# Expert weights streamed in twelve 1 MB chunks instead of six 2 MB chunks

### Which function is being tuned?

```python
def expert_block(args):                     # for every expert e
    xb, e = args
    gate, up = jnp.split(xb @ w_gate_up[e] + b_gate_up[e], 2, axis=-1)   # w_gate_up[e]: 1024 x 2048
    gate = jnp.minimum(gate, SWIGLU_LIMIT)
    up = jnp.clip(up, -SWIGLU_LIMIT, SWIGLU_LIMIT)
    act = gate * jax.nn.sigmoid(SWIGLU_ALPHA * gate) * (up + 1.0)
    return act @ w_down[e] + b_down[e]      # w_down[e]: 1024 x 1024
```

### Which lines change?

A chunk becomes 1 MB, and there are twelve places in the same SBUF. A chunk of gate and up weights is 128 rows, one 8 KB row on each partition. A chunk of down weights is 256 rows, two 4 KB rows on each partition, written with the two rows as an axis of their own in the access patterns. TensorE waits for and releases chunks at every k of gate and up, and at every second k of down. The gather takes unstrided columns, and the turn of `h` strides by 2 where it strode by 4.

```diff
-GU, DN = 4, 2
-CHUNKS = GU + DN
-SLOT = 4 * D
+CHUNKS = KD + KD // 2
...
         def chunk_slot(k):
-            return k if k < 2 else 2 + (k - 1) % 4
+            return k if k < 4 else 4 + (k - 2) % 8
 
         def chunk_view(k):
             n = chunk_slot(k)
-            return weights_at[:, n * SLOT:(n + 1) * SLOT]
+            return weights_at[:, n * 2048:(n + 1) * 2048]
...
             def chunk_dyn(e, k):
                 s = chunk_slot(k)
-                if k < GU:
-                    src = I["w_gate_up"][0, bass.ds(e, 1), k * 2 * P:(k + 1) * 2 * P, :].rearrange("e (p j) c -> p (e j c)", p=P)
+                if k < KD:
+                    src = I["w_gate_up"][0, bass.ds(e, 1), k * P:(k + 1) * P, :].rearrange("e p c -> p (e c)")
+                    dst = chunk_view(k)
                 else:
-                    src = I["w_down"][0, bass.ds(e, 1), (k - GU) * 4 * P:(k - GU + 1) * 4 * P, :].rearrange("e (p j) c -> p (e j c)", p=P)
-                sp.dma_start(chunk_view(k), src).then_inc(s_chunk_in[s], 16)
+                    r = (k - KD) * 2 * P
+                    src = I["w_down"][0, bass.ds(e, 1), r:r + 2 * P, :].rearrange("e (p j) c -> p (e j) c", p=P)
+                    dst = chunk_view(k).rearrange("p (j c) -> p j c", j=2)
+                sp.dma_start(dst, src).then_inc(s_chunk_in[s], 16)
...
             for k in range(CHUNKS):
-                if k < 2:
+                if k < 4:
                     sp.wait_ge(s_mixed, 2 * (CH + HPG))
                     taken(sp, "svct", 1)
                 else:
-                    sp.wait_ge(s_job, last_job[{3: 17, 4: 18, 5: 19, 2: 20}[chunk_slot(k)]])
+                    sp.wait_ge(s_job, last_job[{6: 17, 8: 18, 10: 19, 4: 20}[chunk_slot(k) // 2 * 2]])
                 chunk(0, k)
...
                     if k == CHUNKS - 1:
                         sp.wait_ge(s_y, n33 + 1)
-                    elif k == GU - 1:
+                    elif k == KD - 1:
                         sp.wait_ge(s_gu, n32 * 2)
-                    elif k < GU:
+                    elif k < KD:
                         sp.wait_ge(s_used, n32 * USED + (k + 1 - USED))
...
                 for k in range(KD):
-                    first = k // 2 * 2 * P + k % 2
-                    ks, out = slice(first, first + 2 * P - 1, 2), p_x[:, k * SLOTS:(k + 1) * SLOTS]
+                    ks, out = slice(k * P, (k + 1) * P), p_x[:, k * SLOTS:(k + 1) * SLOTS]
...
-                        if k % 2 == 0:
-                            pe.wait_ge(s_chunk_in[chunk_slot(k // 2)], n32 * 16 + 16)
-                        w = chunk_view(k // 2)[:, (k % 2) * 2 * D:(k % 2 + 1) * 2 * D]
+                        pe.wait_ge(s_chunk_in[chunk_slot(k)], n32 * 16 + 16)
+                        w = chunk_view(k)
...
-                        if k % 2 == 1 and k < KD - 1:
+                        if k < KD - 1:
                             last.then_inc(s_used, 1)
...
                         for k in range(half * PAIRED, (half + 1) * PAIRED):
-                            first = k // 4 * 4 * P + k % 4
-                            last = turn(p_hT[:, k, :], h_tok[:, first:first + 4 * P - 3:4], P)
+                            first = k // 2 * 2 * P + k % 2
+                            last = turn(p_hT[:, k, :], h_tok[:, first:first + 2 * P - 1:2], P)
...
-                        c = GU + k // 4
+                        c = KD + k // 2
...
-                        if k % 4 == 0:
+                        if k % 2 == 0:
                             pe.wait_ge(s_chunk_in[chunk_slot(c)], n32 * 16 + 16)
-                        w = chunk_view(c)[:, (k % 4) * D:(k % 4 + 1) * D]
+                        w = chunk_view(c)[:, (k % 2) * D:(k % 2 + 1) * D]
                         last = column_pair(p_y, actT[:, k, :], w[:, 0:512], w[:, 512:1024], k == 0, k == KD - 1)
                         if k == KD - 1:
                             last.then_inc(s_y, 1)
-                        elif k % 4 == 3:
+                        elif k % 2 == 1:
                             last.then_inc(s_used, 1)
```

More of the change, by code:

```diff
@@ L192, in sem @@
             return ctx.enter_context(nc.semaphore(name))
-        weights_at = sb("weights", [P, CHUNKS * SLOT])
-        scratch = weights_at[:, 0:2 * SLOT]
-        ring = weights_at[:, 2 * SLOT:CHUNKS * SLOT]
+        weights_at = sb("weights", [P, CHUNKS * 2048])
+        scratch = weights_at[:, 0:4 * 2048]
+        ring = weights_at[:, 4 * 2048:CHUNKS * 2048]
         def block_view(name, p=P):
@@ L428, in chunk @@
                 s = chunk_slot(k)
-                if k < GU:
-                    src = I["w_gate_up"][0, e, k * 2 * P:(k + 1) * 2 * P, :].rearrange("(p j) c -> p (j c)", p=P)
-                else:
-                    src = I["w_down"][0, e, (k - GU) * 4 * P:(k - GU + 1) * 4 * P, :].rearrange("(p j) c -> p (j c)", p=P)
-                sp.dma_start(chunk_view(k), src).then_inc(s_chunk_in[s], 16)
+                if k < KD:
+                    src = I["w_gate_up"][0, e, k * P:(k + 1) * P, :]
+                    dst = chunk_view(k)
+                else:
+                    r = (k - KD) * 2 * P
+                    src = I["w_down"][0, e, r:r + 2 * P, :].rearrange("(p j) c -> p j c", p=P)
+                    dst = chunk_view(k).rearrange("p (j c) -> p j c", j=2)
+                sp.dma_start(dst, src).then_inc(s_chunk_in[s], 16)
             def chunk_dyn(e, k):
                 s = chunk_slot(k)
-                if k < GU:
-                    src = I["w_gate_up"][0, bass.ds(e, 1), k * 2 * P:(k + 1) * 2 * P, :].rearrange("e (p j) c -> p (e j c)", p=P)
-                else:
-                    src = I["w_down"][0, bass.ds(e, 1), (k - GU) * 4 * P:(k - GU + 1) * 4 * P, :].rearrange("e (p j) c -> p (e j c)", p=P)
-                sp.dma_start(chunk_view(k), src).then_inc(s_chunk_in[s], 16)
+                if k < KD:
+                    src = I["w_gate_up"][0, bass.ds(e, 1), k * P:(k + 1) * P, :].rearrange("e p c -> p (e c)")
+                    dst = chunk_view(k)
+                else:
+                    r = (k - KD) * 2 * P
+                    src = I["w_down"][0, bass.ds(e, 1), r:r + 2 * P, :].rearrange("e (p j) c -> p (e j) c", p=P)
+                    dst = chunk_view(k).rearrange("p (j c) -> p j c", j=2)
+                sp.dma_start(dst, src).then_inc(s_chunk_in[s], 16)
             for k in range(CHUNKS):
-                if k < 2:
+                if k < 4:
                     sp.wait_ge(s_mixed, 2 * (CH + HPG))
```

### Where does the old version spend its time?

One profiled execution on the slowest core, in us unless ns is written; L12 is line 12 of the kernel. 1 busy time (PEld: TensorE's weight loads), 2 busy tenths in 40 slices (PEclk: granted clock), 3 DMA queues, 4 the chain that ended last, 5 costly groups with the idle time before them and its releaser, 6 DMA issues.

```text
span 1415.0 us, 19012 instructions
## 1 busy us (share of the span) xinstructions
PE 1325.0 (94%) x7729; PEld 633.8 (45%) x7729; DVE 374.2 (26%) x836; ACT 248.4 (18%) x403; POOL 60.4 (4%) x101
## 2 busy tenths in 40 slices
PE   6999959979997999999999999999999999999995
PEld 5666547646753433433343333333343333433333
DVE  3002684221225222212221222212221222212223
ACT  2011212220214111211121112111121111211112
POOL 2022220210000000000000000000000000000000
PEclk9999969999998999999999999999999999999997
DMA  9999574376893799999999999999999999999991
GB/s 338 375 366 346 189 263 180 111 264 250 309 374 137 273 424 429 428 429 429 428 428 430 428 429 428 429 428 430 428 429 428 427 429 428 429 429 428 428 430 78
DMA packets 56939, 515.11 MB, mean 364 GB/s; under 512 B 5380, under 2 KB 6492, under 8 KB 31537
## 3 DMA queue, kind: packets, MB, share of 16 engines
q1 hardware_dynamic: 50000, 493.68, 84.8%
q0 software_dynamic: 6576, 20.25, 4.4%
q10 hardware_dynamic: 336, 0.82, 0.2%
HBM read 511.21 MB, written 47.52 MB: 395 GB/s over the span
## 4 chain that ended last, share of the span: by engine, by line
PE 58%; DMA 35%; DVE 5%; issue 1%; ACT 1%; POOL 0%; SPq 0%; DVEq 0%; ACTq 0%
PE psum L569 55%; DMA weights<-in_w_gate_up 33%; PE psum L572 3%; DMA weights<-in_w_mem_kv 1%; DMA weights<-in_cache_mem_kv 1%; DVE qk L1382 1%; DVE weights L1083 0%; DVE pair L1227 0%; ACT th L1537 0%; DVE samp L1087 0%; POOL weights L512 0%; DVE weights L1079 0%; DVE samp L1081 0%; DVE x L1407 0%; DVE kvt L1273 0%
## 5 line engine op out<-in xcount | busy, mean ns | idle before, releaser
L569 PE MATMUL psum<-weights,wsp 128*64 128x512 f32 x2048 | 487.6, 602 | 12.7 <-DMA weights<-in_w_gate_up 11.3
L569 PE MATMUL psum<-weights,merged 128*64 128x512 f32 (+2 forms) x1152 | 272.8, 595 | 1.5 <-issue 1.5
L569 PEld LDWEIGHTS psum<-weights,wsp 128*64 128x64 f32 x2048 | 129.2, 136 | 255.9 <-issue 202.3
L1352 DVE TENSOR_TENSOR hT<-psum,hT 128x264 f32<-128x264 f32 x264 | 101.8, 428 | 524.8 <-PE psum L569 524.6
L569 PE MATMUL psum<-hT,weights 128*128 128x264 f32 x704 | 165.4, 392 | 1.2 <-DVE pair L1227 0.9
L569 PEld LDWEIGHTS psum<-weights,merged 128*64 128x64 f32 (+2 forms) x1152 | 89.7, 140 | 156.3 <-issue 154.6
L569 PEld LDWEIGHTS psum<-hT,weights 128*128 128x128 f32 x704 | 134.1, 193 | 29.4 <-DVE pair L1227 4.5
L1598 ACT COPY bT<-psum 128x264 f32<-128x264 f32 x33 | 12.5, 378 | 476.8 <-PE psum L572 476.8
L569 PE MATMUL psum<-bT,merged 64*128 64x264 f32 x528 | 94.2, 434 | 1.1 <-ACT merged L1617 0.7
L1382 DVE TENSOR_SCALAR qk<-psum,lowest 128x512 f32<-128x512 f32 x64 | 48.1, 751 | 158.2 <-PE psum L569 154.8
L569 PEld LDWEIGHTS psum<-bT,merged 64*128 64x128 f32 x528 | 39.8, 184 | 106.7 <-issue 103.8
(11 more groups left out here) (267 smaller groups left out, 719.8 us busy)
## 6 DMA issues: line engine op xcount, KB each, us to landing
weights<-in_w_gate_up SPq DMA_DIRECT2D x128, 2048.0 KB, 24.6
weights<-in_w_down SPq DMA_DIRECT2D x64, 2048.0 KB, 22.9
out<-in_cache_win_kv SPq DMA_DIRECT2D x8, 4094.0 KB, 23.4
weights<-in_w_in SPq DMA_DIRECT2D x13, 2048.0 KB, 16.4
out<-in_cache_win_kv SPq DMA_DIRECT2D x2, 4088.0 KB, 19.6
weights<-in_cache_mem_kv POOLq DMA_DIRECT2D x14, 512.0 KB, 6.0
weights<-in_cache_win_kv POOLq DMA_DIRECT2D x42, 128.0 KB, 3.7
weights<-in_w_mem_kv SPq DMA_DIRECT2D x2, 2048.0 KB, 17.6
```

What stands on the lines that cost most here:

```text
L569: return nc.tensor.matmul(out, lhsT, rhs, start=start, stop=stop, **kw)
L1352: V.tensor_tensor(acc[:, c, :], p_a[j % 2][part], acc[:, c, :], ALU.add).then_inc(s_acc, 1)
```

### What were the times without the change?

| | |
|---|---|
| median of 3 runs | 1416.9 us (1412.52 to 1417.94) |
| profiled execution | 1416.9 us, span 1415.0 us |
| TensorE matmul busy | 1325.0 us (94%) |
| TensorE weight load busy | 633.8 us (45%) |
| VectorE, ScalarE, GpSimd busy | 374.2, 248.4, 60.4 us |
| mean granted TensorE clock | 0.974 |
| DMA | 515.11 MB in 56939 packets, mean 364 GB/s |
| chain that ended last | TensorE 58%, DMA 35%, VectorE 5% |

### What was predicted before the run?

The prediction took the expert weight stream at the DMA engines' limit as the bound: plus 15 to 25 us for packets, minus 4 given back, 13 in all as the 10 ns may be high; 1430 us, 8 in 10 between 1413 and 1443.

### Faster or slower?

Change in run time: +0.77%.

The changed kernel took 1428.5 us (1425.23 to 1429.93) where the kernel before took 1417.9 us in runs beside it (1412.52 to 1419.79): 10.6 us slower, a ratio of 1.0077 with a 95% interval of 1.0051 to 1.0103. The difference is under 1%, and clear of the noise. The profiled execution took 1428.0 us, its span is 1426.0 us.

What follows compares the result with a forecast made beforehand.

Steps and rivals of the forecast that it cites:

- its price: Expert weight stream: about 10 ns for each added packet, estimated from 384 GB/s against 429 where weights came in 2 KB runs.
- the step to 8 KB packets: Expert weight stream: one more packet for each 16 KB costs 1.6%, or 15 us over 910.
- The branch that didn't happen: Down weights, a third of the bytes: if they go in 4 KB runs, two more packets there add another 10 us.
- The packets' part of the sum: Expert weight stream: added packets cost plus 15 to 25 us, the upper end with down weights in 4 KB runs.
- What is given back: Both ends of the expert stream: earlier first refill and shorter tail, together minus 4 us in the sum.
- an earlier first refill: Start of the expert stream: the first refill can start after half a chunk's matmuls, about 2 us earlier.
- 1 to 2 us at the end: End of the expert stream: the last load releases TensorE with half as much left, saving 1 to 2 us.
- The prediction's own way out: Weight stream: packet overhead overlaps the previous packet's data, giving 1413 us; chances given: faster 0.10, the same 0.23.

### Why was the prediction right, and which of its terms were off?

It was right: 1430 us was forecast, 1428.5 measured. The mechanism that it named is the one that the runs show, a price for each packet in a stream that sets the time. The total came out closer than its terms did, and that part is luck, as the sum below shows.

In what follows the expert loop is the time from TensorE's first matmul on the experts to the release of ScalarE by the last. It took 926.1 us in the kernel before and 935.2 in the changed one.

**The main cause.** Halving the run that a packet carries from 16 KB to 8 KB makes 16 KB take 621.2 ns on a DMA engine instead of 611.8, so a packet costs 9.4 ns, and the stream of expert weights falls from 428.5 to 422.0 GB/s, 1.5%. This is shown, not only argued: with the loads left at 2 MB and their packets alone cut to 8 KB, the kernel ran at 421.9 GB/s and took 1431.0 us, 13.9 us over the 1417.1 of the kernel before. With 1 MB loads in packets cut on to 4 KB it ran at 409.6 GB/s and took 1455.1 us, again 9.4 ns for each packet added. The Trainium skill ("DMA: Bandwidth & Descriptors", the part on iDMA beside other traffic) has 408.7 GB/s for a load stream with 4 KiB rows; the trace agrees, with 409.6.

**Where the prediction took its price.** It took about 10 ns for each packet from an early stretch, 20 to 60 us into the kernel, at 384 GB/s against 429, as one of 2 KB packets. That reading was in part lucky. The stretch holds packets of 3 KB in the mean, with copies among them, and its rate goes from 355 to 387, 453 and 340 GB/s in steps of 10 us. From 30 to 40 us, where nearly all packets are of 2 KB, the rate was 387 GB/s, which gives 9.4 ns. The forecast was 15 us for the step to 8 KB packets; the loop showed 13.8.

**What bounds the kernel.** The prediction said that the expert weights stream in at the DMA engines' limit, so that the end is where the stream ends. That held up to the last expert. With the engines fully busy at every kernel's own rate, the loop followed the rate: with 2 MB loads 428.5 and 421.9 GB/s went with loops of 926.1 and 939.9 us, with 1 MB loads 422.0 and 409.6 GB/s with 935.2 and 962.6.

**The branch that didn't happen.** The prediction let the down weights go in 4 KB runs for another 10 us. The packet counts rule it out: 24576 more data packets is just the doubling, so adjacent rows went as one 8 KB packet. The packets' part of the sum, 15 to 25 us, was too wide by that.

**What is given back.** Forecast: 2 us from an earlier first refill (the first load of the second expert, into the place that the first expert frees) and 1 to 2 us at the end. The loop of the changed kernel is 4.8 us shorter than that of the kernel with 2 MB loads and the same 8 KB packets. 1.7 us of it is the refill: it is issued 2.13 us after TensorE enters the loop, and was issued 3.84 us after it with 2 MB chunks. The other 3.1 us came at the end, but not as the prediction put it. It had the last load release TensorE with half as much left; no matmul waited for the last load. TensorE waits for the last time for the second chunk of the last expert, and then works at its own pace. With chunks of 1 MB that one lands 905.8 us after the first refill, with 2 MB 911.6 us, 5.7 us later (905.83 and 911.57). With 1 MB chunks it ends 2 MB earlier in the stream, which is 5.0 us at 422 GB/s by division; the remaining 0.7 us wasn't traced. 27.2 us of TensorE's work follow instead of 24.5. 5.7 less 2.7 is 3.0 us, the 3.1 up to rounding.

**The sum.** Packets 13.8, finer chunks -4.8, which makes 9.0 us in the loop. The medians differ by 10.6. The profiled executions differ by 2.2 us ahead of the loop, 1.7 of it in the first 64 matmuls of the kernel, where code and data are the same. The three experiments, too, enter the loop at 466.7 to 467.2 us against 464.9, and took 15.9 to 16.2 us for those 64 matmuls against 14.05. The kernel before has only one trace, so whether that is scatter or follows the program stays open. It is no part of the stream's cause. The forecast of 13 us was 4.0 above the loop's 9.0: 1.2 on the packets, 0.8 on what is given back, and 2 of room for the 4 KB branch. What lies outside the loop, which the prediction didn't have, filled 1.6 of that by chance, and so 13 stands against 10.6.

**The rivals.** The prediction's own way out, that the engines hide a packet's overhead behind the data of the one before, would have given 428 GB/s and 1413 us; it is ruled out by 422. A wait at SyncE, whose load instruction grew from 0.33 us to 1.8 us in the median, looked like a cause and even stood in the chain. It isn't: in the changed kernel the instruction took 0.33 us up to 700 us and the stream ran at 422 GB/s already, and with 2 MB loads and 8 KB packets it took 0.37 us at the same 422 GB/s. Nor is it the number of loads, which doubled at an unchanged 422 GB/s between that kernel and the changed one.

### What carries over to other kernels?

Where a stream of large loads is the limit, count its packets: time for the stream is bytes over the rate with large packets plus a fixed price for each added packet on its engine, here 9.4 ns, the same from 16 KB down to 2 KB. That is 1.5% between 16 KB and 8 KB runs and 4.6% between 16 KB and 4 KB. Lay rows out so that one partition takes neighbouring rows, and let the matmul read the columns that fit; in a queue kept full, 1 MB and 2 MB loads over all partitions ran at the same rate. Finer chunks gave 4.8 us back here, but 1 MB over 128 partitions is 8 KB on each, and the shorter run cost 13.8 us: weigh the two before a chunk is cut. And an issuer of loads that stands held up, even in the chain, needn't set the rate: look for a stretch in which it isn't held up and compare the rates.

### What did the runs show of the hardware that was not expected?

Loads for partitions 0 to 63 and for 64 to 127, 16 KB on each partition, ran at 213 GB/s where loads for 128 partitions run at 429, with all DMA engines shown as fully busy in both cases. The two halves, issued one behind the other on one queue, didn't overlap to make up for it: the kernel took 2340 us instead of 1417. TensorE, which waited for those weights, was busy for 116.5 of the 180 us from 820 to 1000; its granted clock there was 0.81 of full speed in the mean, between its two levels of 1.2 and 2.4 GHz. Its most frequent matmul took 779 ns in the mean over the kernel against 602.

```profile
L573 PE MATMUL psum<-weights,wsp 128*64 128x512 f32 x2048 | 654.9, 779 | 439.0 <-DMA weights<-in_w_gate_up 438.9
```

Two rows that are neighbours at both ends were sent as one packet even though the access patterns name them on an axis of their own.

SyncE's load instruction took 0.33 us with 16 KB packets and 2 MB loads, 0.37 us with 2 MB loads and 8 KB packets. With 1 MB loads of 8 KB packets it took 0.33 us up to 700 us and 1.8 us in the median of the whole stream, and with 4 KB packets it grew from 0.54 to 2.2 us. The stream's rate stayed at 422 and at 410 GB/s as it grew.
